# Which engine turns the rotary embedding: thirteen ropes from GpSimd to VectorE

**Profile.** One profiled execution on the slowest core, in us unless ns is written; L12 is line 12 of the kernel. 1 busy time (PEld: TensorE's weight loads), 2 busy tenths in 40 slices (PEclk: granted clock), 3 DMA queues, 4 the chain that ended last, 5 costly groups with the idle time before them and its releaser, 6 DMA issues.

```text
span 1049.4 us, 17552 instructions
## 1 busy us (share of the span) xinstructions
PE 964.1 (92%) x7100; PEld 914.3 (87%) x7100; DVE 405.8 (39%) x747; ACT 403.7 (38%) x724; POOL 367.8 (35%) x181
## 2 busy tenths in 40 slices
PE   4887897999999889899999479999999999999995
PEld 1786897999988889778888279999999999999995
DVE  5877966777754323143100752222222221000005
ACT  4753334565546545343333372222222222222221
POOL 2120036546443231234454013333333333444440
PEclk9998998999999999999999789999999999999998
DMA  9911012232131014337854002222222221222212
GB/s 369 328 52 44 7 62 98 93 116 99 53 115 53 26 48 143 139 146 267 304 188 186 20 21 81 82 86 89 83 80 80 80 80 55 84 83 84 83 56 91
DMA packets 33662, 111.57 MB, mean 106 GB/s; under 512 B 4224, under 2 KB 7296, under 8 KB 33216
## 3 DMA queue, kind: packets, MB, share of 16 engines
q1 hardware_dynamic: 29216, 102.48, 27.7%
q10 hardware_dynamic: 4112, 6.93, 1.8%
q0 software_dynamic: 272, 1.31, 0.3%
HBM read 100.38 MB, written 10.32 MB: 105 GB/s over the span
## 4 chain that ended last, share of the span: by engine, by line
PE 77%; issue 8%; DVE 5%; ACT 5%; POOL 1%; ACTq 0%; DVEq 0%; POOLq 0%
PE pj L1494 52%; PE pj L1706 12%; PE pvb L1616 3%; PE lg L1466 2%; PE tb L1600 2%; PE pj L1679 1%; PE lg L1729 1%; PE lg L1731 1%; PE lg L1730 1%; PE pj L1485 1%; DVE ro L537 1%; ACT hf L963 1%; ACT hh L967 1%; ACT zs L789 0%; ACT zs L788 0%
## 5 line engine op out<-in xcount | busy, mean ns | idle before, releaser
L1494 PE MATMUL pj<-hh,whi 128*128 128x288 f32 x1248 | 276.9, 303 | 17.9 <-DVE hl L1163 11.1
L1494 PE MATMUL pj<-hh,wlo 128*128 128x288 f32 x1248 | 268.8, 297 | 0.0
L1494 PE MATMUL pj<-hl,whi 128*128 128x288 f32 x1248 | 268.4, 297 | 0.0
L1494 PEld LDWEIGHTS pj<-hh,whi 128*128 128x128 f32 x1248 | 201.1, 191 | 22.4 <-issue 16.6
L1494 PEld LDWEIGHTS pj<-hh,wlo 128*128 128x128 f32 x1248 | 202.4, 190 | 0.0
L1494 PEld LDWEIGHTS pj<-hl,whi 128*128 128x128 f32 x1248 | 202.2, 190 | 0.0
L1021 POOL TENSOR_TENSOR wlo<-raw,whi 128x1024 fp32r<-128x1024 f32 x53 | 129.7, 2447 | 191.4 <-ACT whi L708 186.3
L1077 POOL TENSOR_TENSOR wlo<-raw,whi 128x1024 fp32r<-128x1024 f32 x41 | 98.2, 2395 | 198.9 <-ACT whi L988 198.9
L1418 DVE TENSOR_TENSOR ft<-pj,sg 128x576 f32<-128x576 f32 x22 | 16.7, 759 | 192.6 <-PE pj L1494 192.6
L1092 POOL TENSOR_TENSOR dlo<-rawd,dhi 128x1408 fp32r<-128x1408 f32 x16 | 51.6, 3226 | 82.6 <-ACT dhi L971 82.6
L988 ACT ACTIVATE whi<-raw 128x1024 fp32r<-128x1024 f32 x41 | 43.4, 1057 | 95.6 <-PE pj L1494 95.6
(11 more groups left out here) (179 smaller groups left out, 1611.0 us busy)
## 6 DMA issues: line engine op xcount, KB each, us to landing
raw<-in_w_s SPq DMA_DIRECT2D x94, 512.0 KB, 3.5
rawa<-in_w_ada SPq DMA_DIRECT2D x32, 512.0 KB, 6.2
rawd<-in_w_d SPq DMA_DIRECT2D x16, 704.0 KB, 4.1
raw<-in_w_ada SPq DMA_DIRECT2D x16, 512.0 KB, 10.1
g_raw<-gz ACTq DMA_DIRECT2D x16, 288.0 KB, 2.1
gate<-g_raw SPq DMA_DIRECT2D x8, 576.0 KB, 4.0
rawv<-in_w_v SPq DMA_DIRECT2D x8, 324.0 KB, 4.9
xt<-in_xT SPq DMA_DIRECT2D x2, 1152.0 KB, 6.7
```

The source lines that it names most:

```text
L1494: ins = mm(pj[tile % 2][:, h, 0:HALF], w[:, slot(c), b:b + P], x[:, kc, h * HALF:(h + 1) * HALF], start=(kc == first and w is whi and x is ...
```

**Timings so far.**

| what | value |
|---|---|
| time, median of 3 | 1053.51 us (1053.1 to 1054.34) |
| the profiled execution's own time, its span | 1051.3 us, 1049.4 us |
| PE busy | 964.1 us (92%) |
| DVE (VectorE) busy | 405.8 us (39%) |
| ACT (ScalarE) busy | 403.7 us (38%) |
| POOL (GpSimd) busy | 367.8 us (35%) |
| chain that ended last | PE 77%, issue 8%, DVE 5%, ACT 5%, POOL 1% |
| ropes on DVE, first products begin | 47.4 to 78.7 us (5) |
| ropes on POOL, first products begin | 148.2 to 379.4 us (13) |
| of them, between 205 and 290 us | 5 |

**Reference program.**

```python
def rope(x, pos):
    half = x.shape[-1] // 2
    inv = 1.0 / (ROPE_THETA ** (jnp.arange(half, dtype=jnp.float32) / half))
    ang = pos.astype(jnp.float32)[:, None] * inv[None, :]
    ...
    out = jnp.concatenate([x1 * cos - x2 * sin, x2 * cos + x1 * sin], axis=-1)

def project(h, pos, w_in):
    z = h @ w_in
    qa, ka, va, qi, ki, wi, qb, kb, vb, ga, gb = jnp.split(z, SPLIT_POINTS, axis=-1)
    qa = rope(qa...); ka = rope(ka...); qi = rope(qi...); ki = rope(ki, pos)
    qb = rope(qb...); kb = rope(kb...)
```

**Modification.** The thirteen later ropes are issued by VectorE, at the same step of the schedule ("end", where a chunk's projection is complete); GpSimd keeps the low part that followed it there.

```diff
@@ block.gpsimd
             for s in SCHED:
                 if s[0] == "end":
                     c = s[1]
-                    if CH[c] not in ROPE_AT:
-                        lo(c + RING)
-                    else:
-                        r = ROPE_AT[CH[c]]
-                        if r >= N_KI:
-                            turns_of(pool, c, r)
-                        lo(c + RING)
+                    lo(c + RING)
@@ block.vector
             for s in SCHED:
                 if s[0] == "end":
-                    if ROPE_AT.get(CH[s[1]], N_KI) < N_KI:
+                    if CH[s[1]] in ROPE_AT:
                         rope(s[1])
```

**Effect.** The kernel now needs 2.3% more time.

The changed kernel took 1079.31 us (median of 4, 1076.28 to 1080.97) against 1053.92 us before on the same chip: ratio 1.0232, 95% interval 1.0206 to 1.0258, about 25 us slower. The profiled execution spans 1078.0 us.

The account below looks back on a forecast made before the run. The prediction took TensorE to bound the kernel where the change acts. About 2 us of late logits and about 1 us ahead of unit 0 summed to 3 us more, giving 1056.5 us, between 1051.8 and 1063 us.

Parts of the forecast that it names:

- TensorE bounds the attention, so only waiting on TensorE counts.: In two stretches of the differential attention TensorE was busy 85.0 of 85.0 us; the change could move only waiting on TensorE.
- A rope (two products and their sum) takes 4.31 us on VectorE, since its sum is held by the low part that GpSimd makes.: Thirteen moved ropes: 4.31 us each on VectorE, no less than GpSimd's 4.28; products 0.76 us each, the held sum 2.84.
- What GpSimd no longer holds up on VectorE gives part of it back.: On VectorE in the attention, fewer hold-ups by GpSimd would return part of the ropes' added time; no size given.
- Some eight units come late by 0 to 1 us each, about 2 us in all.: In the attention, some units' logits come late, 0 to 1 us for each of some eight ropes, about 2 us together.
- After unit 20 VectorE has room.: In the attention behind unit 20, VectorE was taken to have room for the ropes; no loss was counted there.
- About 1 us more ahead of unit 0, the attention's first.: Ahead of unit 0, TensorE's 5.41 us wait grows about 1 us: three top-k rounds stand between rope and low part.
- The other side: with unheld sums the wait of 5.41 us shrinks and the time ends at 1051.5.: If VectorE's sums are not held in the attention, ropes take 2.3 us, TensorE's wait shrinks 2 us, total 1051.5 us.

**Why the prediction was wrong.**

The kernel was forecast at 1056.5 us and took 1079.31; the direction was right, the size off by a factor of over eight (3 us forecast, 25 measured).

The main cause: at ten of the thirteen end steps (where a chunk's projection is complete) VectorE was kept from its next step for 5.7 to 7.5 us (its stand), 1.4 to 3.2 for ScalarE's copies, 1.5 for two products and 2.8 for a sum, which for 2 us of that was held by GpSimd's low part of a weight chunk. Stands of 3.6 to 5.5 us cost nothing in the total; the longer ones came out at TensorE. The number that shows it: with GpSimd's low parts ordered behind the sums, and nothing else changed, the kernel took 1054.74 us (ratio to the kernel before 1.0003).

- *TensorE bounds the attention, so only waiting on TensorE counts.* Right: 15.0 us more idle time of TensorE in the attention, and 10.9 us more busy time with nearly the same matmuls, of which 3.6 and 5.0 also show in two variants that took the time of the kernel before (in one VectorE waits for ScalarE's copies without doing the ropes, in the other GpSimd's low parts are ordered behind the sums). The prediction had priced waits and left out the second part.
- *A rope (two products and their sum) takes 4.31 us on VectorE, since its sum is held by the low part that GpSimd makes.* Right in mechanism and size: the thirteen sums took 34.6 us, and 9.9 us with the low parts behind them. The Trainium skill says in "SBUF — State Buffer", section "SBUF: two separate sides", that a VectorE instruction with two SBUF inputs and a GpSimd instruction that reads SBUF take one pair of ports in turns, each for a whole instruction. The trace agrees: the held sum ended 0.61 us after the low part, and took 0.76 us when nothing held it.
- *What GpSimd no longer holds up on VectorE gives part of it back.* Right, but it did not count: VectorE's ropes took 56.4 us in the attention and its busy time rose by only 38.6, so its other instructions took about 18 us less (those that make the low parts of the turned keys 10.4 us in place of 21.1). The time was lost all the same.
- *Some eight units come late by 0 to 1 us each, about 2 us in all.* This is the step that failed. The 21.6 us of ropes were set against VectorE's 22.1 us of idle time in 85 us, a mean over many periods, and the wait for the copies was named without a price of its own (22.0 us at ten end steps). What counts is one period: 2.9 us of waiting for the copies and 4.3 for the rope, then two top-k rounds, ahead of a maximum on which ScalarE and, by that, TensorE wait. In the one period followed in the trace TensorE lost 3.02 us. In place of about 2 us, units 0 to 19 lost 14.4 us. A kernel in which VectorE only waited that long, without a single added instruction, took 1075.32 us; one in which it waited only for the copies, 1055.29.
- *After unit 20 VectorE has room.* Wrong: units 20 to 39 took 117.7 us in place of 110.7. A part of these 7.0 us is not the change's, as the two variants that took the time of the kernel before show 112.8 and 114.3. VectorE's busy time is low there (20.48 us of 40 in the changed kernel), but a unit's maximum waits behind the rope there too: one of TensorE's new waits, 1.27 us, stands behind the rope of 339 us.
- *About 1 us more ahead of unit 0, the attention's first.* TensorE's wait there rose by 1.4 us (5.41 to 6.81), as argued; the first maximum came 4.5 us later, 3.4 of them from the change, because the rope of the second B key (its first product held for 2.92 us) stood ahead of it as well.
- *The other side: with unheld sums the wait of 5.41 us shrinks and the time ends at 1051.5.* In the changed kernel the sums were held. When they were not, the wait did shrink to 2.68 us, but the time only came back to that of before.

Stands of 1.4 to 3.2 us (the wait for the copies alone) and 3.6 to 5.5 us (ropes that nothing holds) left the time at 1055.29 and 1054.74 us; stands of 5.7 to 7.7 us gave 1075.32 and 1079.31. Where the loss sets in is not shown, and it is not one length for all periods: in the changed kernel TensorE did not wait at all behind a stand of 6.3 us (the rope of 261 us), and waited 3.02 us behind one of 7.2 us (the rope of 207 us).

**What to carry to other kernels.**

Before work is moved onto an engine that walks a schedule in order, add up how long it stands at that step, waits and collisions included, and look at what comes behind it in that one period; mean idle time says whether the work fits, not whether it comes in time. Where the moved instructions collide with another engine, one wait that orders the two can be worth the whole change: here it took 25 us off. And work put one step group later, after the steps that other engines wait for, may cost next to nothing (1057.61 us with eleven of the thirteen ropes moved so, with VectorE 90% busy in a stretch of 50 us).

**What the runs showed of the hardware.**

A held instruction does not show as idle time: the sum's record grew from 0.76 to 2.82 us, and counted as busy. It is found by comparing one form's durations (757/758/2834 ns min, median, max in the kernel with the low parts behind the thirteen sums; the long ones are among the indexer's five, which still collided) and by looking for the engine whose instruction ended just before.

A wait of TensorE can be followed by a slower stretch. After one of 2.05 us the granted clock fell to a mean of 0.64, between the level of 1.2 GHz (0.50) and that of 2.4 GHz (1.00), as the changed kernel's stretches show:

```profile
250.00:254.00 4.00, 1.96 (x15) 1.72 (x13) 3.77 (x9) 0.82 (x3) 0.15 (x1) 1.00 0.38 131
254.00:258.00 4.00, 3.99 (x17) 3.70 (x18) 3.62 (x13) 1.78 (x6) 0.00 (x0) 0.64 0.01 2
258.00:262.00 4.00, 4.00 (x31) 4.00 (x30) 2.00 (x3) 3.94 (x10) 0.20 (x1) 0.94 0.02 4
262.00:266.00 4.00, 4.00 (x34) 4.00 (x33) 3.93 (x6) 0.60 (x1) 2.43 (x1) 1.00 0.12 34
```

In the 4 us after the wait it did 17 matmuls at 0.64, in a later 4 us 34 at 1.00 (of shapes that are not all alike), and a pair of matmuls of 288 columns took 0.68 us in place of 0.42. Not every wait was followed by this: after the one of 3.02 us the clock stayed at 1.00. What decides it is not shown here.
